# Seven block products in place of eight in the q/k/v/o projection of a hybrid decoder step

**Trace summary.** The page is one execution under the profiler, slowest core; times in us unless marked ns, Lnnn a source line. Parts: engine busy times, 40 slices in busy tenths (PEclk is TensorE's granted clock), DMA queues, the critical chain, the costliest instruction groups (busy, mean ns, idle before and its releaser), DMA issues.

```text
span 1394.4 us, 15096 instructions
## 1 busy us (share of the span) xinstructions
PE 1320.6 (95%) x6164; PEld 969.0 (69%) x6164; DVE 516.1 (37%) x1003; ACT 247.8 (18%) x362; POOL 143.9 (10%) x198
## 2 busy tenths in 40 slices
PE   5999999999999999999999999999989988999964
PEld 2688888877778888888888877777668844444421
DVE  0627524555354020004555643331245463111117
ACT  1122211121111010003322222220001111111114
POOL 0000005970000000000000001101000010000020
PEclk9999999999999999999999999999999999999987
DMA  9611322122524122212212264538472544999943
GB/s 389 263 62 61 118 70 91 55 87 78 197 91 147 65 91 91 68 64 71 84 52 74 91 204 160 182 122 300 174 291 99 188 171 149 346 354 342 336 141 128
DMA packets 46611, 214.25 MB, mean 154 GB/s; under 512 B 5456, under 2 KB 19120, under 8 KB 32328
## 3 DMA queue, kind: packets, MB, share of 16 engines
q1 hardware_dynamic: 32720, 158.18, 31.4%
q0 software_dynamic: 13824, 55.13, 11.3%
HBM read 181.60 MB, written 32.05 MB: 153 GB/s over the span
## 4 chain that ended last, share of the span: by engine, by line
PE 85%; DMA 7%; DVE 5%; ACT 2%; issue 1%; SPq 0%; DVEq 0%; POOL 0%; ACTq 0%; POOLq 0%
PE PS L634 55%; PE PS L1146 6%; PE PS L1047 4%; PE PS L1164 3%; DMA ring<-in_wstream 2%; DMA proj<-in_wexp 2%; DMA ring<-in_wexp 2%; PE PS L663 1%; PE PS L994 1%; PE PS L749 1%; PE PS L934 1%; PE PS L780 1%; PE PS L924 1%; PE PS L698 1%; DVE uT L1967 1%
## 5 line engine op out<-in xcount | busy, mean ns | idle before, releaser
L634 PE MATMUL PS<-uT,ring 128*128 128x272 f32 x2688 | 632.0, 394 | 0.3 <-ACTq L1273 0.3
L634 PEld LDWEIGHTS PS<-uT,ring 128*128 128x128 f32 x2688 | 506.3, 190 | 115.2 <-issue 14.4
L634 PE MATMUL PS<-proj,ring 128*128 128x272 f32 x768 | 181.2, 393 | 1.6 <-ACT proj L1320 1.6
L634 PEld LDWEIGHTS PS<-proj,ring 128*128 128x128 f32 x768 | 144.6, 190 | 33.9 <-issue 2.8
L1146 PE MATMUL PS<-proj,work 128*128 128x512 f32 x160 | 71.8, 602 | 3.4 <-DMA proj<-in_wexp 3.3
L1047 PE MATMUL PS<-ring,merged 128*128 128x256 f32 x256 | 59.0, 389 | 0.0
L1146 PEld LDWEIGHTS PS<-proj,work 128*128 128x128 f32 x160 | 30.1, 194 | 38.5 <-issue 37.5
L1047 PEld LDWEIGHTS PS<-ring,merged 128*128 128x128 f32 x256 | 49.1, 195 | 8.0 <-issue 1.3
L1787 DVE TENSOR_TENSOR work<-PS,tg 128x512 f32<-128x512 f32 x8 | 5.5, 692 | 121.2 <-PE PS L897 121.0
L2088 DVE TENSOR_TENSOR work<-work,PS 128x256 f32<-128x256 f32 x16 | 6.7, 421 | 112.1 <-ACT work L1480 111.0
L1224 ACT COPY proj<-PS 128x544 f32<-128x544 f32 x24 | 14.7, 613 | 172.3 <-PE PS L634 172.3
(11 more groups left out here) (437 smaller groups left out, 1346.2 us busy)
## 6 DMA issues: line engine op xcount, KB each, us to landing
ring<-in_wstream SPq DMA_DIRECT2D x79, 1024.0 KB, 5.0
proj<-in_wexp SPq DMA_DIRECT2D x10, 3072.0 KB, 13.9
ring<-in_wexp SPq DMA_DIRECT2D x6, 3072.0 KB, 11.8
expert_rows<-proj SPq DMA_DIRECT2D x16, 512.0 KB, 12.7
proj<-in_caug POOLq DMA_DIRECT2D x10, 514.0 KB, 5.8
out_cm_s<-proj POOLq DMA_DIRECT2D x10, 514.0 KB, 4.4
proj<-in_wstream SPq DMA_DIRECT2D x4, 1024.0 KB, 9.1
expert_rows<-proj POOLq DMA_DIRECT2D x1, 4096.0 KB, 14.1
```

Of the source, the lines that this page charges most:

```text
L634: last = mm(acc(mi)[:, h, :], wblk(b % RING, kt, mi), rhs[:, kt, h * HALF:(h + 1) * HALF], start=kt == 0, stop=kt == KT - 1)
```

**Timings so far.**

| | value |
|---|---|
| time, median of 3 runs | 1392.98 us (1391.31 to 1396.33) |
| the profiled execution: its span | 1394.4 us |
| PE busy | 1320.6 us (95%), 6164 matmul records |
| DVE busy | 516.1 us (37%) |
| ACT busy | 247.8 us (18%) |
| POOL busy | 143.9 us (10%) |
| chain that ended last | PE 85%, DMA 7%, DVE 5%, ACT 2% |
| mean granted TensorE clock | 0.986 of full speed |

**Computes.**

```python
z, xbc, dt, q, k, v, ig, fg, og, up, gl = jnp.split(u @ lw['w_in'], _IN_OFFSETS, axis=-1)
...
qh = q.astype(f32).reshape(b, t, M_HEADS, M_HEADDIM)
kh = k.astype(f32).reshape(b, t, M_HEADS, M_HEADDIM) * (M_HEADDIM ** -0.5)
vh = v.astype(f32).reshape(b, t, M_HEADS, M_HEADDIM)
...
y_ssd = rms_norm(y.reshape(b, t, SSD_INNER).astype(u.dtype) * jax.nn.silu(z), lw['ssd_norm_w'])
```

**Change tried.** Each of the twelve q/k/v blocks is seen as a 2 x 2 matrix of quarters: inner tiles 0 to 3 and 4 to 7, output tile 0 and 1; `uT` likewise, by inner half and token half. Strassen's scheme (in Winograd's form) forms the four quarters of the result from seven products of a quarter by a quarter, 4 matmuls each. The combinations of `uT` (`F5`, `F6`, `F7`, `F3`) are formed once; those of the weights (`XT1`, `XT2`, `XT4` and one in place in the ring) once a block, all on VectorE. Per block ScalarE makes two copies (`kept1`, and the first result quarter) and VectorE five sums out of PSUM. Products that are added go into the same bank. The norm of the SSD branch is spread over the loop of the blocks, and a prefetch on GpSimd's queue that waited for its end (`br_ready`) waits for the last product.

```diff
+QKV_BLOCKS = [("qkvo", i) for i in QKV]
+FAST = {x: n for n, x in enumerate(QKV_BLOCKS)}
+PRODUCTS, SUMS, WSUMS = 7, 5, 4
...
-        g += 8 if name == "poolw" else 2
-        a += {"ada": 0, "out": 0, "poolw": 8}.get(name, 2)
+        g += 8 if name == "poolw" else PRODUCTS if (name, i) in FAST else 2
+        a += 0 if (name, i) in FAST else {"ada": 0, "out": 0, "poolw": 8}.get(name, 2)
...
+        F5, F6, F7, F3 = [work[:, a:a + 1088].rearrange("p (q t) -> p q t", q=4) for a in (0, 2564, 3652, 6656)]
+        XT1, XT2, XT4 = [work[:, a:a + 512].rearrange("p (q n) -> p q n", q=4) for a in (1088, 4740, 7744)]
+        kept1, part2, part3 = G[:, 3, 0:HALF], G[:, 3, HALF:NT], G[:, 5, 0:HALF]
...
+        def quarter(b, k, m):
+            return ring[:, b % RING, :].rearrange("p (k q m n) -> p k q m n", k=2, q=4, m=2)[:, k, :, m, :]
+        def corner(t, k, h):
+            return t[:, 4 * k:4 * k + 4, h * HALF:(h + 1) * HALF]
+        def out_quarter(i, h, m):
+            return proj[:, qkv_tile(2 * i) + m, h * HALF:(h + 1) * HALF]
...
-            pool.wait_ge(br_ready, 1)
+            pool.wait_ge(group_done, product(*QKV_BLOCKS[-1], 7))
...
+            def fast_product(bank, w, x, first):
+                for q in range(4):
+                    last = mm(PS[:, bank, 0:HALF], w[:, q, :], x[:, q, :], start=first and q == 0, stop=q == 3,
+                              skip_group_check=True)
+                last.then_inc(group_done, 1)
+            def fast_block(name, i, x):
+                b, n = AT[name, i], FAST[name, i]
+                wait_block(b)
+                if n:
+                    pe.wait_ge(c11_out, n)
+                else:
+                    for s in acc_free:
+                        pe.wait_ge(s, ACCS[name, i] // 2 + 1)
+                    pe.wait_ge(forms_ready, 4)
+                fast_product(0, quarter(b, 0, 0), corner(x, 0, 0), True)
+                pe.wait_ge(weight_sums, WSUMS * n + 2)
+                if n:
+                    pe.wait_ge(sums_out, SUMS * (n - 1) + 2)
+                fast_product(1, XT2, F6, True)
+                pe.wait_ge(p1_kept, n + 1)
+                fast_product(0, quarter(b, 1, 0), corner(x, 1, 0), False)
+                pe.wait_ge(weight_sums, WSUMS * n + 3)
+                pe.wait_ge(sums_out, SUMS * n + 1)
+                fast_product(1, quarter(b, 0, 1), F7, False)
+                if n:
+                    pe.wait_ge(sums_out, SUMS * n)
+                fast_product(2, XT1, F5, True)
+                pe.wait_ge(weight_sums, WSUMS * n + 4)
+                fast_product(3, XT4, corner(x, 1, 1), True)
+                pe.wait_ge(sums_out, SUMS * n + 3)
+                fast_product(2, quarter(b, 1, 1), F3, False)
...
-            for n, i in enumerate(QKV):
-                dense_block("qkvo", i, uT)
+            for n, (name, i) in enumerate(QKV_BLOCKS):
+                fast_block(name, i, uT)
                 if n == 1:
                     pe.wait_ge(sq_added, KT - 1)
                     for h in range(2):
                         last = mm(PS[:, 4 + h, 0:HALF], mean, SQ[0][:, h * HALF:(h + 1) * HALF], start=True, stop=True)
                     last.then_inc(ssq_psum, 1)
-            pe.wait_ge(evac_qk, 24)
+            pe.wait_ge(c11_out, len(FAST))
+            pe.wait_ge(sums_out, SUMS * len(FAST))
...
-            def evac_half(name, n, dst):
-
-                act.wait_ge(group_done, done(name, n // 2, n % 2))
-                nc.scalar.copy(halves(proj[:, dst, :]), acc(n % 2)).then_inc(acc_free[n % 2], 1)
-
-            def evacuated(name, i, s, n):
-
-                for x in acc_free:
-                    act.wait_ge(x, ACCS[name, i] // 2 + 2)
-                act.sem_inc(s, n)
+            def fast_copies(name, i):
+                n = FAST[name, i]
+                act.wait_ge(group_done, product(name, i, 1))
+                if n:
+                    act.wait_ge(sums_out, SUMS * (n - 1) + 2)
+                nc.scalar.copy(kept1, PS[:, 0, 0:HALF]).then_inc(p1_kept, 1)
+                act.wait_ge(group_done, product(name, i, 3))
+                nc.scalar.copy(out_quarter(i, 0, 0), PS[:, 0, 0:HALF]).then_inc(c11_out, 1)
...
+            do(v.tensor_tensor(F5, corner(uT, 0, 1), corner(uT, 1, 1), ALU.subtract), forms_ready)
+            do(v.tensor_tensor(F6, corner(uT, 0, 0), F5, ALU.subtract), forms_ready)
+            do(v.tensor_tensor(F7, corner(uT, 0, 1), corner(uT, 0, 0), ALU.subtract), forms_ready)
+            do(v.tensor_tensor(F3, corner(uT, 1, 0), F6, ALU.subtract), forms_ready)
...
             merge_half(2, 6)
             merge_half(2, 7)
-            dve.wait_ge(sd_ready, 1)
-            do(v.reciprocal(SQ[1], SQ[0]))
-            for i in range(8):
-                do(v.scalar_tensor_tensor(proj[:, 12 + i, :], proj[:, 12 + i, :], vv("ssd_norm_w", i), SQ[1],
-                                          ALU.mult, ALU.mult), dve_step if i < 7 else br_ready)
-            dve.wait_ge(ssd_stdone, NS + 1)
-
+            def fast_second(name, i):
+                n = FAST[name, i]
+                dve.wait_ge(group_done, product(name, i, 2))
+                dve.wait_ge(p1_kept, n + 1)
+                do(v.tensor_tensor(part2, PS[:, 1, 0:HALF], kept1, ALU.subtract), sums_out)
+            def fast_third(name, i):
+                dve.wait_ge(group_done, product(name, i, 4))
+                do(v.tensor_tensor(part3, PS[:, 1, 0:HALF], kept1, ALU.subtract), sums_out)
+                dve.wait_ge(group_done, product(name, i, 5))
+                do(v.tensor_tensor(out_quarter(i, 1, 1), PS[:, 2, 0:HALF], part3, ALU.add), sums_out)
+            def fast_c21(name, i):
+                dve.wait_ge(group_done, product(name, i, 6))
+                do(v.tensor_tensor(out_quarter(i, 1, 0), PS[:, 3, 0:HALF], part3, ALU.subtract), sums_out)
+            def fast_c12(name, i):
+                dve.wait_ge(group_done, product(name, i, 7))
+                do(v.tensor_tensor(out_quarter(i, 0, 1), PS[:, 2, 0:HALF], part2, ALU.add), sums_out)
+            def sums_12(name, i):
+                b, n = AT[name, i], FAST[name, i]
+                dve.wait_ge(w_loaded[b % RING], 16 * (b // RING))
+                do(v.tensor_tensor(XT1, quarter(b, 0, 0), quarter(b, 0, 1), ALU.add), weight_sums)
+                do(v.tensor_tensor(XT2, XT1, quarter(b, 1, 1), ALU.add), weight_sums)
+            def sums_34(name, i):
+                b = AT[name, i]
+                do(v.tensor_tensor(quarter(b, 0, 1), quarter(b, 0, 1), quarter(b, 1, 1), ALU.add), weight_sums)
+                do(v.tensor_tensor(XT4, XT2, quarter(b, 1, 0), ALU.add), weight_sums)
+            sums_12(*QKV_BLOCKS[0])
+            sums_34(*QKV_BLOCKS[0])
+            for n, (name, i) in enumerate(QKV_BLOCKS):
+                if i == 8:
+                    dve.wait_ge(ssd_stdone, NS + 1)
+                fast_second(name, i)
+                if n == 3:
+                    dve.wait_ge(sd_ready, 1)
+                    do(v.reciprocal(SQ[1][:, 0:HALF], SQ[0][:, 0:HALF]))
+                if n >= 4:
+                    do(v.scalar_tensor_tensor(proj[:, 8 + n, :], proj[:, 8 + n, :], vv("ssd_norm_w", n - 4), SQ[1],
+                                              ALU.mult, ALU.mult), dve_step if n < 11 else br_ready)
+                fast_third(name, i)
+                if n < 11:
+                    sums_12(*QKV_BLOCKS[n + 1])
+                fast_c21(name, i)
+                if n < 11:
+                    sums_34(*QKV_BLOCKS[n + 1])
+                fast_c12(name, i)
+                if n == 3:
+                    do(v.reciprocal(SQ[1][:, HALF:NT], SQ[0][:, HALF:NT]))
+            dve.wait_ge(c11_out, len(FAST))
             do(v.memset(vaug[:, :, 256:257], 1.0))
-            dve.wait_ge(evac_qk, 24)
...
```

More of the change, by code:

```diff
@@ L92, in done, with product @@
     return GROUPS[AT[name, i]] + half + 1
+def product(name, i, k):
+    return GROUPS[AT[name, i]] + k
 NE = 16
@@ L277, in program @@
         ada_rows, ada_psum = sem("ada_rows"), sem("ada_psum")
-        ada_ready, u_ready, gates_psum, xrow_ready, row_dve = (
-            sem("ada_ready"), sem("u_ready"), sem("gates_psum"), sem("xrow_ready"), sem("row_dve"))
+        u_ready, gates_psum, xrow_ready, row_dve = (
+            sem("u_ready"), sem("gates_psum"), sem("xrow_ready"), sem("row_dve"))
         rexp_ready, rln_ready, rowexp_ready, rows_ready = (
@@ L291, in program @@
             sem("sq_ready"), sem("sq_added"), sem("ssq_psum"), sem("sd_ready"), sem("br_ready"), sem("gate_ready"), sem("gate_used"))
-        evac_qk, og_ready = sem("evac_qk"), sem("og_ready")
+        og_ready = sem("og_ready")
+        forms_ready, weight_sums, p1_kept, c11_out, sums_out = (
+            sem(n) for n in ("forms_ready", "weight_sums", "p1_kept", "c11_out", "sums_out"))
         ml_kv, ml_sc, ml_va, ml_d, ml_exp, ml_w, ml_qs, ml_num, ml_h, ml_sd, ml_hn, ml_hT, ml_out = (
@@ L305, in program @@
```

(26 more changed lines are left out.)

**Estimate beforehand.** TensorE was taken to bound the stretch, its dense matmuls running without a break. Before, less matmuls, plus start gap, less shorter end, plus a handover wait: 1392.98 - 22.0 + 1.1 - 0.2 + 0.5 = 1372.4 us, range 1369.0 to 1379.0.

**After the run.** Faster: a run takes 1.4% less time than it did.

The changed kernel took 1374.58 us, median of its runs (1374.17 to 1377.88), beside 1394.65 us before, the median of four runs (the three that gave the time before the change, and one of 1397.49 us): ratio 0.9861, 95% interval 0.9837 to 0.9884. Two further sets of runs gave 0.9856 (0.9831 to 0.9880) and 0.9852 (0.9832 to 0.9872).

A forecast was written before the change was run, and what follows sets the result against it.

The forecast's parts named there:

- 22.0 us for the matmuls: Twelve q/k/v blocks on TensorE: four matmuls fewer in each, 48 x 0.458 = 22.0 us saved, all on the path.
- The price of a matmul: TensorE's unbroken chain before the change: 640 records, 320 matmuls, in 146.68 us, so 0.458 us each.
- The start: Ahead of the first product: it needs both PSUM pairs free, where the old block needed one; 1.1 us added.
- The end: Behind the last product: a 0.45 us sum replaces the 0.62 us copy; 0.2 us saved.
- Handovers: Between engines at the products: 0.5 us added for a wait that shows at a handover.
- strongest way to the other side: Each of 84 product boundaries drains TensorE for 0.3 us: 25 us come back, 1397 us; chance of slower 0.03.
- VectorE's work: Per block: four weight sums, five result sums and one scaling, 5.9 us against 12.8 us for the seven products.
- four combinations of `uT`: Combinations of the activations on VectorE, ahead of the first product: they fall into its idle time.
- What follows: The kernel behind this stretch: starts earlier as a whole and keeps its length.
- The margin: VectorE's 5.9 us a block against 12.8 us; except at the start, results needed no sooner than one product (1.83 us) later.

**Why the prediction was right.**

The forecast of 1372.4 us was 0.2% under the measured 1374.58 us, and the direction was right. The main cause: TensorE ran this stretch without a break, before the change and after it, and 48 of its 384 matmuls are gone, 22.0 us. With an eighth product put back in every block, and nothing else changed, the kernel took 1396.09 us, a ratio of 1.0013 to the kernel before, and the stretch grew by 21.1 us.

That the forecast came this close is in part luck. It was 20.6 us less than 1392.98 us, the median of the first three runs; the medians of four runs fell by 20.1 us, from 1394.65 us, and the stretch by 20.67 us. The 22.0 us for the matmuls were right, but the small terms beside them were off by 0.2 to 0.5 us each and nearly cancelled, as told below under start, end and handovers.

**The price of a matmul.** It was taken as the length of an unbroken chain divided by its records, 0.458 us for a pair of records, and not from the mean duration of 394 ns of a record, which counts overlapping time twice. Before, 640 records took 146.68 us; after, 560 took 128.35 us: 229.2 ns in both. So 48 matmuls are 22.0 us, and the stretch from the pooling branch's last matmul to the scan's first transpose went from 177.65 to 156.98 us, 20.67 us less.

**The start.** A gap of 1.1 us was forecast, because the first product waits for both pairs of banks: 1.13 us was measured, and it is the longest wait of TensorE in the stretch. With that wait narrowed to the pair that the product writes, and the first weight sums made earlier, the gap was gone. The number was right by a wrong reading, though: it was put as the time in which VectorE empties the second pair, and by the rows of before that is 0.83 us (449.35 to 450.18). The handovers between the engines are the other 0.3 us. And the restart behind the gap, not forecast, cost 0.24 us more: the next 112 records took 25.91 us, and 25.67 us where there was no gap.

**The end.** A gain of 0.2 us was forecast from a shorter last evacuation (0.45 us for 0.62). The gap went from 0.72 to 0.68 us, so hardly anything came of it: the sum is shorter than the copy, but the handovers around it took 0.23 us in place of 0.10.

**Handovers.** The 0.5 us allowed for a wait at a boundary did not occur. The forecast's strongest way to the other side, 0.3 us at each of 84 boundaries, did not come either. The pace of the records is the same with the added waits, so a wait that is already fulfilled cost TensorE nothing that the profile shows. A wait that was not fulfilled was dear, and more than that 0.3 us: with the third product directly behind the first, the same matmuls took 20.1 us longer, 0.64 us at each copy by ScalarE, 0.85 us at each sum by VectorE and 0.1 us at each restart. What keeps the saving is the order of the seven products, which puts one product of 1.83 us between a result and the product that needs it.

**VectorE's work.** Forecast were 5.9 us a block against 12.8 us of products; by the rows after it is 4 x 0.692 + 5 x 0.441 + 0.785 = 5.76 us. The four combinations of `uT`, 1.29 us each, were done at 434.30 us, 14 us ahead of the stretch, in idle time as forecast. Twice the weight sums left the time at 1374.27 us, with 1.8 us lost in the stretch, at the first block and at the reciprocal. Three times made it 1400.93 us, at 76% busy on VectorE: then the chain of sums from the fifth product to the subtraction ahead of the next block's fourth product had grown longer than the products between. The engine's name is no part of the cause: with the weight sums on GpSimd, at 1.27 us each in place of 0.69, the stretch was 155.85 us from the first product on, as with all of them on VectorE.

**What follows.** It was forecast to move up as a whole. From the first transpose to the end it took 767.4 us before and 767.6 us after. Two other profiles of the changed kernel have 763.9 and 764.4 us there, so that the two agree this closely is chance.

The margin had been argued in two ways, by VectorE's busy time per block and by the product that lies between a result and its reader. The runs show that the second decides, counted along the longest chain of sums between two products.

**What to carry to other kernels.**

Where TensorE runs without a break, a scheme with fewer products is worth just the matmuls it leaves out, at the pace of the unbroken chain, as long as every sum is done before its reader's turn: 22.0 us here, of which a gap at the start took back 1.4 us. Test that along the chain of sums between two products, not by the busy share, and order the products so that another one stands between a result and its reader. At the ends of such a stage look for waits that are wider than what the first product overwrites or the next reader needs: narrowing two of them took the stretch from 156.98 to 154.75 us.

**What the runs showed of the hardware.**

With the weight sums on GpSimd, those of the first block ran beside VectorE's seven additions of the RMS norm, and both engines slowed. First VectorE's group of these additions with the change, then with the sums on GpSimd (busy us, mean ns), then GpSimd's timeline:

```profile
L1827 DVE TENSOR_TENSOR G<-G 128x544 f32<-128x544 f32 x7 | 5.1, 725 | 0.2
```

```profile
L1848 DVE TENSOR_TENSOR G<-G 128x544 f32<-128x544 f32 x7 | 8.9, 1270 | 0.2
```

```profile
434.77 1.81 POOL L572 TENSOR_TENSOR work<-ring 128x512 f32<-128x512 f32 x1 [4.56 <-DVE work L1845]
436.66 1.64 POOL L572 TENSOR_TENSOR work<-work,ring 128x512 f32<-128x512 f32 x1
...
460.63 1.27 POOL L572 TENSOR_TENSOR work<-work,ring 128x512 f32<-128x512 f32 x1
```

The additions, both inputs in SBUF (the on-chip memory in which the kernel keeps its tiles), took 1270 ns on average in place of 725 ns, and GpSimd's sums 1.63 to 1.81 us in place of 1.27 us. VectorE's sums with one input in PSUM, which later ran beside GpSimd's, kept their 442 ns. The Trainium skill says in "SBUF — State Buffer", section "Who interferes with whom", that a VectorE instruction with two SBUF inputs contends with a GpSimd instruction that reads SBUF, and that one with at most one SBUF input outside certain fast modes does not. This trace agrees with both halves. Here it cost nothing, because VectorE still waited 4.13 us for TensorE ahead of its last multiplication by a gate.

The clock showed itself once. With three times the weight sums TensorE stood still for 3.56 us ahead of one product. It started again at full speed, and its granted clock then fell to 0.50 of full speed, the lower of its two levels (1.2 GHz), from 520.5 to 522.5 us, before it rose again while TensorE ran on without a break. The two products behind that wait took 5.61 us, and 3.92 us behind a wait of 1.67 us. Behind the other waits of its twelve blocks, 0.75 to 2.13 us, the granted clock stayed at 1.00. This one wait thus cost 1.7 us more than the time it lasted.
